# The order of the final sums, and where GpSimd waits for scattered rows, in an encoder layer with a mixture of experts

**Trace summary.** One profiled execution on the slowest core, in us unless ns is written; L12 is line 12 of the kernel. 1 busy time (PEld: TensorE's weight loads), 2 busy tenths in 40 slices (PEclk: granted clock), 3 DMA queues, 4 the chain that ended last, 5 costly groups with the idle time before them and its releaser, 6 DMA issues.

```text
span 1256.9 us, 18232 instructions
## 1 busy us (share of the span) xinstructions
PE 1180.9 (94%) x6310; PEld 970.1 (77%) x6310; DVE 662.9 (53%) x1292; ACT 468.1 (37%) x982; POOL 264.6 (21%) x384
## 2 busy tenths in 40 slices
PE   6999999999998999999999999999995999999955
PEld 5888888878887888888889788768684888887732
DVE  6332332311116888523457465556467998885247
ACT  6222223210005666311234233445322676764223
POOL 3322222200002222100101010010004233554344
PEclk9999999999999999999999999999996999999978
DMA  9573443863139312543203001632498899979966
GB/s 310 138 247 106 128 161 96 271 141 65 33 80 223 88 25 58 165 134 117 83 18 111 30 1 67 210 143 91 189 347 319 308 384 347 375 292 353 405 263 243
DMA packets 112263, 225.18 MB, mean 179 GB/s; under 512 B 39862, under 2 KB 52158, under 8 KB 112062
## 3 DMA queue, kind: packets, MB, share of 16 engines
q1 hardware_dynamic: 88942, 168.64, 40.3%
q0 software_dynamic: 17856, 43.02, 10.2%
q10 hardware_dynamic: 5392, 12.59, 3.0%
HBM read 180.89 MB, written 69.78 MB: 199 GB/s over the span
## 4 chain that ended last, share of the span: by engine, by line
PE 86%; DVE 3%; issue 3%; DMA 3%; SPq 2%; ACT 2%; POOL 1%; DVEq 0%; ACTq 0%; POOLq 0%
PE bank L565 18%; PE bank L567 17%; PE bank L566 17%; PE bank L2293 6%; PE bank L2092 4%; PE bank L2221 3%; PE bank L2072 3%; PE bank L2259 3%; PE bank L2279 2%; PE bank L2081 2%; PE bank L2018 2%; PE bank L2230 2%; PE bank L2155 2%; PE bank L2331 2%; DMA at<-v_att 1%
## 5 line engine op out<-in xcount | busy, mean ns | idle before, releaser
L565 PE MATMUL bank<-at,at 128*128 128x512 f32 (+1 forms) x1192 | 442.6, 371 | 5.8 <-DVE at L560 3.3
L567 PE MATMUL bank<-at,at 128*128 128x512 f32 (+1 forms) x1192 | 432.0, 362 | 0.0
L566 PE MATMUL bank<-at,at 128*128 128x512 f32 (+1 forms) x1192 | 431.3, 362 | 0.0
L565 PEld LDWEIGHTS bank<-at,at 128*128 128x128 f32 x1192 | 226.4, 190 | 40.3 <-DVE at L560 4.0
L567 PEld LDWEIGHTS bank<-at,at 128*128 128x128 f32 x1192 | 225.8, 189 | 35.3
L566 PEld LDWEIGHTS bank<-at,at 128*128 128x128 f32 x1192 | 226.3, 190 | 32.5
L560 DVE TENSOR_TENSOR at<-at,at 128x1024 fp32r<-128x1024 f32 (+2 forms) x162 | 183.8, 1148 | 86.4 <-ACT at L555 83.5
L555 ACT ACTIVATE at<-at 128x1024 fp32r<-128x1024 f32 (+2 forms) x162 | 154.4, 988 | 150.9 <-DVE at L1531 49.4
L894 POOL TENSOR_TENSOR at<-at 128x1 f32<-128x1 f32 x88 | 24.6, 280 | 505.2 <-ACT at L1259 283.5
L2293 PE MATMUL bank<-at,at 128*128 128x512 f32 x156 | 74.2, 597 | 3.3 <-ACT at L1333 3.3
L1169 ACT ACTIVATE at<-at,at 128x256 f32<-128x256 f32 (+1 forms) x96 | 51.6, 538 | 48.9 <-DVE at L1484 48.7
(11 more groups left out here) (214 smaller groups left out, 1420.1 us busy)
## 6 DMA issues: line engine op xcount, KB each, us to landing
at<-in_w_exp_gate SPq DMA_DIRECT2D x39, 512.0 KB, 7.9
at<-in_w_exp_up SPq DMA_DIRECT2D x39, 512.0 KB, 11.1
at<-in_w_exp_down SPq DMA_DIRECT2D x39, 512.0 KB, 12.1
at<-y_tok SPq DMA_DIRECT2D x24, 512.0 KB, 11.9
at<-in_w_in SPq DMA_DIRECT2D x6, 1024.0 KB, 11.3
xT_hi_all<-at POOLq DMA_DIRECT2D x12, 512.0 KB, 3.9
xT_lo_all<-at POOLq DMA_DIRECT2D x12, 512.0 KB, 5.7
at<-xT_hi_all SPq DMA_DIRECT2D x3, 2048.0 KB, 10.4
```

The costliest lines, as they stand in the source:

```text
L565: nc.tensor.matmul(out, w_hi, x_hi, start=(k == 0), stop=False)
L566: nc.tensor.matmul(out, w_lo, x_hi, start=False, stop=False)
L567: last = nc.tensor.matmul(out, w_hi, x_lo, start=False, stop=(k == len(terms) - 1))
```

**Old kernel.**

| what | before |
|---|---|
| median of 3 runs (lowest to highest) | 1259.21 us (1258.43 to 1261.88) |
| the profiled execution: its time, its span | 1258.43 us, 1256.9 us |
| PE busy | 1180.9 us, 94% of the span |
| DVE, ACT, POOL busy | 662.9, 468.1, 264.6 us |
| mean granted TensorE clock | 0.977 of full speed |

**Reference program.**

```python
def encoder_trunk(x, mem, ...):
    h = x
    h = h + parallel_mixer(rmsnorm(h, g_mix[l]), ...)
    h = h + memory_cross_attention(rmsnorm(h, g_xattn[l]), rmsnorm(mem, g_mem[l]), ...)
    h = h + hierarchical_moe(rmsnorm(h, g_moe[l]), ...)
    return rmsnorm(h, g_final)

def hierarchical_moe(hn, w_rg, w_re, w_gate, w_up, w_down):
    ...                                   # gates: top-1 group, then top-2 experts in it
    act = jax.nn.silu(hg) * hu * gates[..., None]
    out = jnp.einsum('nef,efd->nd', act, w_down)
```

**Patch.** FINAL_ORDER and BY_PE name other tiles in another order; the numbers of tiles for VectorE (7) and TensorE (5) stay. VectorE no longer waits for all scatters ahead of its first addition (tile 0), which now precedes the last two diagonals. GpSimd waits in each overflow block for that block's scatter to land, and once ahead of them for the 32 blocks' scatters; it no longer waits for the diagonals ahead of the first patch.

```diff
-FINAL_ORDER = (0, 4, 1, 5, 2, 6, 3, 8, 7, 10, 9, 11)
-BY_PE = (1, 2, 3, 7, 9)
+FINAL_ORDER = (0, 4, 5, 6, 1, 7, 2, 8, 9, 10, 3, 11)
+BY_PE = (5, 1, 2, 9, 3)
 BY_DVE = tuple(t for t in FINAL_ORDER if t not in BY_PE)
...
         def added_count(t):
-            return 2 * len(BY_PE) + 2 * (BY_DVE.index(t) + 1)
+            return 2 * 3 + 2 if t == 0 else 2 * len(BY_PE) + 2 * (BY_DVE.index(t) + 1)
...
                 gather(b + RING)
                 scatter(b)
+            for j in range(2):
+                pool.wait_ge(y_sent[j], 16 * NE // 2)
             used = pool.value_load(over_n[0:1, 0:1], min_val=0, max_val=NOVER)
...
                         gather(b + RING)
                     scatter(b)
+                    pool.wait_ge(y_sent[b % 2], 16 * (b // 2 + 1))
...
-            pool.wait_ge(f_add, 2 * len(BY_PE))
             patch(1)
...
-            used = dve.value_load(over_n[0:1, 0:1], min_val=0, max_val=NOVER)
-            dve.wait_ge(y_sent[0], 16 * (NE // 2) + 16 * ((used + 1) // 2))
-            dve.wait_ge(y_sent[1], 16 * (NE // 2) + 16 * (used // 2))
+            add_experts(0)
             for m in (3, 4):
                 make_diag(m)
-            add_experts(0)
             scale_rows(0)
...
-                pe.wait_ge(f_add, 2 * (m + 1))
+                pe.wait_ge(f_add, 2 * (m + 1) if m < 3 else 2 * (m + 2))
```

**Outcome.** Run time went up by 0.51%.

| what | before | after |
|---|---|---|
| median of 7 runs each (lowest to highest) | 1259.21 us (1256.89 to 1261.88) | 1265.57 us (1264.26 to 1267.26) |
| ratio to before, 95% interval | | 1.0051, 1.0041 to 1.0062 |
| the profiled execution: time, span | 1258.43, 1256.9 us | 1269.17, 1267.6 us |

The change makes the kernel 0.5% slower, 6.4 us between the medians. The profiled execution of the changed kernel is 3.6 us above its median, so the two traces differ by 10.7 us of span; what they show has the direction and the place of the loss, and more than its usual size.

A forecast was written before the change was run, and what follows sets the result against it. The prediction took the start of TensorE's first final sum to bound the end: 3.5 us gained by tile 5 less about 2 us for a later last scatter, 1.5 us faster, 1257.7 us, range 1254.3 to 1261.5.

The forecast's parts named there:

- What bounds the end: End of kernel: TensorE sums five token tiles, other engines follow; the time follows the first sum's start, 1216.78 us before.
- Tile 5 first: Start of final sums: tile 5 needs no patch, only two loads, there near 1213.3 us; sums start some 3.5 us earlier.
- Tile 0's addition ahead of the scatters: VectorE's final additions: adding tile 0 earlier only fills idle time, as additions and scalings per sum stay the same.
- The failed step: Seven overflow blocks: GpSimd's wait makes rounds about 8.3 us against 6.9; last scatter lands 1 to 3 us later.
- The named way to a slower time: Overflow blocks: landings of 7.4 us or more every round stall evacuations, last scatter 8 us late, 1263.7 us; slower 0.11.

**Why the prediction was wrong.**

The main cause of the measured 0.5% (1265.57 against 1259.21 us) is GpSimd's new waits for landed scatters, one ahead of the overflow blocks and one behind each overflow scatter. Against the kernel before that ran beside them (1258.28 us), the kernel with these waits alone took 1268.34 us, a ratio of 1.0087; with the new order of tiles alone it took 1256.09 us, a ratio of 0.9988 (0.9978 to 0.9998); and with the whole change but the waits 1256.97 us, which can't be told from before.

- **What bounds the end.** The prediction said that the time follows the start of the first sum on TensorE. That held: in the traces of all six kernels it is 39.8 to 40.6 us from that start to the end of the span. In the changed kernel the sums started 10.4 us later (1216.78 to 1227.16 us), and the span grew by 10.7.
- **Tile 5 first.** Predicted: the sums start 3.5 us earlier, as tile 5 needs no patch. The mechanism held, the size was too large: with the order alone the sums started 2.65 us sooner after the last scatter, in the changed kernel 1.65 us sooner. In time, the order alone gave 1.5 us (0.3 to 2.8).
- **Tile 0's addition ahead of the scatters.** Predicted to fill idle time only. The runs fit that: with it, and without the waits, 1256.97 us; without it, 1256.09.
- **The failed step: how late the last scatter comes.** The prediction priced only the wait in each of the seven overflow blocks: a landing of 6.7 us, then a gather and a scatter of about 1.3 us each, together 8.3 us a round against 6.9 before, with GpSimd catching up when landings get short; so 1 to 3 us late in all. The trace of the changed kernel has 12.0 us (1203.70 to 1215.73), the one with the waits alone 8.2 us (to 1211.88). The first of these is an execution 3.6 us above its kernel's median, so usually it is less. Of the 12.0 us, 0.9 were there ahead of the first new wait. The wait ahead of the overflow, which the sum put at nothing, adds 5.7: its round takes 10.8 us (1158.38 to 1169.22) where it took 5.1. The four rounds behind it take 8.6 to 9.4 us against 6.7 to 7.2 and add 8.5. The last two, with short landings, take 5.8 and 4.6 us and give back only 3.1. The round was also mis-sized: it is the landing plus 2.2 us, namely 0.85 us of GpSimd's own instructions from the landing to the next gather, which the prediction left out, and 1.31 us from gather to scatter. Its 8.3 us don't come out of its own terms either: 6.7 plus 1.3 for the gather alone is 8.0, and plus both 9.3.
- **The named way to a slower time came out in part.** The prediction priced a last scatter 8 us late, with evacuations that stall, at 1263.7 us; 1265.57 was measured. The evacuations did stall (30 us of waits for landings against 6). But the condition was a landing of 7.4 us or more in every round, and no overflow scatter of the changed kernel took longer than 7.2. The lateness came from the round at the entry and from GpSimd's own instructions, so that the price is near the time is in part luck. In the chain of waits the last scatter follows GpSimd's own queue: it left 2.2 us after the landing of the one before it.

Two more readings support the cause. When GpSimd waited in each block for the scatter of the block before instead of its own, and not ahead of the blocks, the kernel took 1255.58 us, so waiting instructions in the loop cost nothing that the runs show. And scatters took no longer to land than before (6.7 us in the median in both); before, that time lay beside the next block's work. No run parts the wait ahead of the overflow from those in the blocks; that split rests on the traces.

**What to carry to other kernels.**

An engine that issues a transfer and then waits for that same transfer has one such transfer in flight at a time. Here GpSimd's round became the landing plus an issue gap of 2.2 us, and the landing to use is that of the loaded stretch (here 6.7 us, not 2.4). Compare that sum with the period of the pipeline (here 8.9 against 6.9 us) before such a wait goes in, and count the round at the entry of the loop too. If a wait is needed for a later reader, put it one block behind (1255.58 us here) or once behind the loop, on the reader's side (1256.97 us here).

**What the runs showed of the hardware.**

A scatter of at most 128 rows landed in 2.4 to 2.6 us when the queues were nearly empty (from 1206 to 1218.4 us of the changed kernel they moved 8 GB/s), and in 6.7 to 7.8 us when loads kept them at 403 GB/s (three scatters, 1158 to 1185 us). The number of bytes isn't the reason. These are packets, MB and share of 16 engines of GpSimd's queue in the changed kernel, first from 1178.6 to 1185.3 us, where a scatter took 6.7 us, then from 1215.7 to 1218.4, where one took 2.6:

```profile
q0 software_dynamic: 288, 0.03, 3.4%
...
q0 software_dynamic: 288, 0.05, 9.4%
```

The scatter of 1196.68 us still took 6.5 us while the queues ran down from 320 to 51 GB/s, so the rate of the queues alone doesn't tell a landing.

The Trainium skill's page "DMA: Bandwidth & Descriptors", section "Anatomy of one DMA", puts the fixed part of a transfer issued from GpSimd at about 2.0 us and says that most of it is the completion and not the setup. The landings of 2.4 us, with 0.01 MB moved, are near that. Those of 6.7 us are far above it: most of such a landing is something else than that fixed part. The runs show that it goes with loads under way in the queues, and not what it consists of.
